# Linear attention between projection matmuls: two score levels in one place, and an earlier first tile

**Profile.** The page is one execution under the profiler, slowest core; times in us unless marked ns, Lnnn a source line. Parts: engine busy times, 40 slices in busy tenths (PEclk is TensorE's granted clock), DMA queues, the critical chain, the costliest instruction groups (busy, mean ns, idle before and its releaser), DMA issues.

```text
span 1780.7 us, 31506 instructions
## 1 busy us (share of the span) xinstructions
PE 1748.4 (98%) x11517; PEld 1611.5 (90%) x11517; DVE 785.2 (44%) x1641; ACT 504.9 (28%) x1155; POOL 530.5 (30%) x486
## 2 busy tenths in 40 slices
PE   6999999999999999999999999999999999999999
PEld 5999999989999999999899989999999888888887
DVE  7754540455445421111465666652222543454333
ACT  6311110133433310000334444330011443343332
POOL 4256420322232232423555555642332000000000
PEclk8999999999999999999999999999999999999999
DMA  7432211344344332212333342335535665665654
GB/s 257 141 90 71 82 53 40 92 109 110 96 118 130 92 91 79 79 55 75 86 111 92 104 124 86 108 121 154 161 103 164 198 231 163 217 215 164 200 166 136
DMA packets 246130, 220.84 MB, mean 124 GB/s; under 512 B 26018, under 2 KB 210676, under 8 KB 244596
## 3 DMA queue, kind: packets, MB, share of 16 engines
q1 hardware_dynamic: 171828, 176.68, 31.7%
q10 hardware_dynamic: 74232, 43.23, 8.9%
HBM read 169.71 MB, written 52.24 MB: 125 GB/s over the span
## 4 chain that ended last, share of the span: by engine, by line
PE 90%; DVE 3%; ACT 2%; DMA 1%; issue 1%; ACTq 1%; POOL 1%; SPq 0%; DVEq 0%; POOLq 0%
PE p L1855 19%; PE p L1857 18%; PE p L1856 18%; PE p L1946 7%; PE p L1950 7%; PE p L1948 7%; PE p L593 1%; DVE far_q L1156 1%; PE p L1890 1%; PE p L1889 1%; PE p L1891 1%; PE p L621 1%; PE p L920 1%; PE p L605 1%; PE p L933 1%
## 5 line engine op out<-in xcount | busy, mean ns | idle before, releaser
L1855 PE MATMUL p<-x_hi,w_lo 128*128 128x384 f32 x2016 | 697.4, 346 | 0.0
L1857 PE MATMUL p<-x_hi,w_hi 128*128 128x384 f32 x2016 | 676.3, 335 | 0.0
L1856 PE MATMUL p<-x_lo,w_hi 128*128 128x384 f32 x2016 | 675.0, 335 | 0.0
L1855 PEld LDWEIGHTS p<-x_hi,w_lo 128*128 128x128 f32 x2016 | 379.1, 188 | 18.7 <-issue 13.5
L549 POOL TENSOR_TENSOR w_hi<-raw,small 128x512 fp32r<-128x512 f32 x164 | 173.5, 1058 | 718.8 <-PE p L1857 702.7
L1856 PEld LDWEIGHTS p<-x_lo,w_hi 128*128 128x128 f32 x2016 | 379.5, 188 | 0.2
L1857 PEld LDWEIGHTS p<-x_hi,w_hi 128*128 128x128 f32 x2016 | 378.9, 188 | 0.0
L2157 DVE TENSOR_TENSOR w_lo<-raw,w_hi 128x512 fp32r<-128x512 f32 x192 | 132.2, 691 | 207.1 <-ACT w_hi L1803 207.1
L553 POOL TENSOR_TENSOR w_lo<-raw,w_hi 128x512 fp32r<-128x512 f32 x164 | 215.9, 1316 | 12.9
L1803 ACT ACTIVATE w_hi<-raw 128x512 fp32r<-128x512 f32 x192 | 120.8, 631 | 242.8 <-PE p L1950 215.2
L1946 PE MATMUL p<-w_hi,x_lo 128*128 128x512 f32 x570 | 160.2, 389 | 0.8 <-DVE w_lo L2157 0.8
(11 more groups left out here) (191 smaller groups left out, 1728.9 us busy)
## 6 DMA issues: line engine op xcount, KB each, us to landing
raw<-in_w_out SPq DMA_DIRECT2D x192, 256.0 KB, 3.4
raw<-in_w_in SPq DMA_DIRECT2D x164, 256.0 KB, 4.3
h_t<-xn SPq DMA_DIRECT2D x126, 192.0 KB, 1.9
work<-h_t SPq DMA_DIRECT2D x24, 384.0 KB, 6.3
out<-work SPq DMA_DIRECT2D x36, 256.0 KB, 4.5
work<-h_t ACTq DMA_DIRECT2D x16, 512.0 KB, 4.6
work<-h_t ACTq DMA_DIRECT2D x32, 256.0 KB, 3.9
work<-in_x_prompt SPq DMA_DIRECT2D x32, 256.0 KB, 5.1
```

What stands on the lines that cost most here:

```text
L1855: pe.matmul(out, w_lo[:, k, :], x_hi[:, k, tok], start=(k == 0), stop=False)
L1856: pe.matmul(out, w_hi[:, k, :], x_lo[:, k, tok], start=False, stop=False)
L1857: mm = pe.matmul(out, w_hi[:, k, :], x_hi[:, k, tok], start=False, stop=(k == KT - 1))
```

**Starting point.**

| what | value |
|---|---|
| median of 3 runs | 1782.55 us (1779.71 to 1783.87) |
| profiled execution, its own time | 1782.52 us |
| its span in the trace | 1780.7 us |
| TensorE matmul busy | 1748.4 us (98%) |
| VectorE busy | 785.2 us (44%) |
| ScalarE busy | 504.9 us (28%) |
| GpSimd busy | 530.5 us (30%) |
| share of TensorE in the chain that ended last | 90% |
| granted TensorE clock, mean | 0.995 |

**Task.**

```python
def step(S, inp):
    qc, kc, vc, ac = inp
    bcum = jnp.cumsum(ac, axis=1)
    diff = bcum[:, :, None] - bcum[:, None, :]
    decay = jnp.exp(jnp.where(causal[None, :, :, None, None], diff, -jnp.inf))
    att = jnp.einsum('bijhd,bjhd->bhij', qc[:, :, None] * decay, kc)
    o = (jnp.einsum('bhij,bjhe->bihe', att, vc)
         + jnp.einsum('bihd,bhde->bihe', qc * jnp.exp(bcum), S))
    blast = bcum[:, -1]
    S = (jnp.exp(blast)[..., None] * S
         + jnp.einsum('bjhd,bjhe->bhde', kc * jnp.exp(blast[:, None] - bcum), vc))
    return S, o
```

**Change tried.** The second and third level are multiplied at one step of the item (39, and 41 in the first tile), where they had a step each (33 and 39; 37 and 42). The first level moves from step 26 to 27, keys from 19 to 20, values stay at 28. In the first tile all stages move to lower steps. The two levels of the running streams are issued together at step 34 (before: 28 and 33), with their diagonal and keys one step later. ScalarE prepares the first linear tile (loads and the table of functions) inside the last cached sequence, and VectorE's clearing of the buffers waits for two transposes in place of the last stores.

```diff
--- before.py
+++ after.py
@@ -957,16 +957,16 @@
 
             logits, values, diagonal, keys, level, outputs, _ = linear_stages(pe, t)
             if first:
-                steps = (9, 20, 23, 33, 47)
-                quarters = (31, 37, 42)
+                steps = (3, 17, 21, 29, 47)
+                together = 41
             else:
-                steps = (4, 16, 19, 28, 47)
-                quarters = (26, 33, 39)
+                steps = (4, 16, 20, 28, 47)
+                together = 39
             stages = dict(zip(steps, (logits, diagonal, keys, values, outputs)))
             if not first:
                 stages[11] = linear_stages(pe, t - 1)[-1]
-            for i, step in enumerate(quarters):
-                stages[step] = lambda i=i: level(i)
+            stages[28 if first else 27] = lambda: level(0)
+            stages[together] = lambda: [level(i) for i in range(1, len(LEVELS))]
             return stages
 
         class linear_act:
@@ -995,11 +995,12 @@
 
             def first(self):
                 act = self.act
-                act.wait_ge(sl_ini, 3)
+                act.wait_ge(sb_new, DEC_BATCH)
                 for n in range(NG):
                     act.wait_ge(s_store[n], 16 * (J_ATT + (GV0 - GQ0) // P))
+                self.load(0)
                 act.dma_start(l_og[:, 0:2], consts[:, 0:2]).then_inc(sl_st, 16)
-                self.load(0)
+                act.preload_act_table_set("natural_log_exp_and_others")
                 act.sem_inc(sl_og, 1)
 
             def exp(self, t, i, out, in_, scale):
@@ -1008,7 +1009,8 @@
             def gates(self, t):
 
                 act = self.act
-                act.preload_act_table_set("natural_log_exp_and_others")
+                if not (type(t) is int and t == 0):
+                    act.preload_act_table_set("natural_log_exp_and_others")
                 act.wait_ge(sl_log, t + 1)
                 for half in range(2):
                     ins = act.activation(l_e[0][:, half * 256:half * 256 + 256], log_bank[half][:, 0:256], ACT.Abs)
@@ -1100,7 +1102,7 @@
 
             def first(self):
                 dve = self.dve
-                dve.wait_ge(sb_w, 16 * 6)
+                dve.wait_ge(sb_xt, 2)
                 dve.memset(far, 0.0)
                 dve.memset(l_s, 0.0).then_inc(sl_ini, 1)
                 dve.memset(l_att, 0.0).then_inc(sl_ini, 1)
@@ -1270,9 +1272,8 @@
 
             def levels(self):
                 logits, values, diagonal, keys, level, _, _ = linear_stages(self.pe, T, dec=True)
-                stages = {2: logits, 13: linear_stages(self.pe, T - 1)[-1], 17: diagonal, 21: keys, 38: values}
-                for i, step in enumerate((28, 33)):
-                    stages[step] = lambda i=i: level(i)
+                stages = {2: logits, 13: linear_stages(self.pe, T - 1)[-1], 18: diagonal, 22: keys, 38: values}
+                stages[34] = lambda: [level(i) for i in range(len(DEC_LEVELS))]
                 return stages
 
             def half(self, h, half):
@@ -1559,7 +1560,7 @@
                 act.dma_start(win_kp, b_ex[0]).then_inc(sb_w, 16)
                 act.dma_start(win_ks[:, CACHE - DEC_SEQ:CACHE, :], b_ex[1]).then_inc(sb_w, 16)
 
-            def sequence(self, b):
+            def sequence(self, b, between=lambda: None):
                 act = self.act
                 more = not (type(b) is int and b == DEC_BATCH - 1)
 
@@ -1578,6 +1579,7 @@
                     act.activation(b_ptc, pb[:, 0:256], ACT.Copy).then_inc(sb_pc, 1)
                     act.wait_ge(sb_pt, 2 * b + 2)
                     act.activation(b_ptn, nb[0:DEC_SEQ, 0:256], ACT.Copy).then_inc(sb_pc, 1)
+                    between()
                     act.wait_ge(sb_av, b + 2)
                     act.activation(b_o[:, :, ds(b * DEC_SEQ, DEC_SEQ)],
                                    ob[:, 0:P].rearrange("p (h n) -> p h n", h=N_HEADS // 2), ACT.Copy)\
@@ -1767,9 +1769,8 @@
             linear.load_lr(0)
             with act.Fori(J_DEC, J_GLA - 1) as j:
                 item(j, nothing, nothing, cached.sequence(j - J_DEC))
-            item(J_GLA - 1, nothing, nothing, cached.sequence(DEC_BATCH - 1))
+            item(J_GLA - 1, nothing, nothing, cached.sequence(DEC_BATCH - 1, linear.first))
             cached.last()
-            linear.first()
             item_late(J_GLA, nothing, item_silu, linear.tile(0))
             with act.Fori(J_GLA + 1, J_GLA + NTP) as j:
                 item_late(j, item_silu, item_silu, linear.tile(j - J_GLA))
```

**After the run.** Run time stayed within half a per cent, down by 0.38%.

The changed kernel takes 1774.44 us (median of 6, 1772.03 to 1775.66) against 1782.17 us (median of 6, 1779.71 to 1783.87): 7.7 us less, a ratio of 0.9962 with a 95% interval of 0.9951 to 0.9972. Its profiled execution took 1773.76 us, and its span is 1772.0 us.

What follows compares the result with a forecast made beforehand. TensorE, busy for 98% of the span, was taken to bound the kernel. Steady tiles 5.0, first tile 3.4 and running streams 0.1 summed to 8.5 us less, for 1774.0 us, range 1769.5 to 1779.5.

Steps and rivals of the forecast that it cites:

- the steady tiles: Seven linear tiles after the first: 0.72 us saved in each, from hidden waits and joined levels, 5.0 us together.
- the first tile: First linear tile: 3.2 us from shorter or vanished waits and 0.2 us from joined levels, 3.4 us together.
- two waits of TensorE: Steady tiles: first level's 0.35 us wait and keys' transposes 0.28 us late, nearly all hidden; counted 0.52 us a tile.
- one break into the stream of large matmuls: Steady tiles: joining two levels removes one entry and one exit on TensorE, 0.2 us a tile.
- strongest way to a slower time: Every tile: GpSimd's weight split beside VectorE's products, late masked copies; TensorE waits 1.7 us, end near 1786 us; slower: 0.05.
- the logits, the diagonal and the first level: First tile: their TensorE waits of 1.0, 0.6 and 0.5 us all go.
- the third level's 2.05 us: First tile: TensorE's wait for the third level, given as 2.1 us, of which half was expected to remain.
- forward by 2 to 6 steps: First tile: stages come forward by this much, while ScalarE's first gate can start some 5 us earlier.
- the joined levels 0.2 us: First tile: multiplying the second and third level together saves 0.2 us.
- Running streams: Running streams: 0.2 us at most, since values follow the joined levels by only four steps; 0.1 us in the sum.
- The path: Whole kernel: TensorE bounds it through all eight linear tiles, and all 8.5 us saved lie on the path.

**Why the prediction was right, and where it was wrong.**

The forecast was 1774.0 us, faster, in a range of 1769.5 to 1779.5; 1774.44 us was measured. The time was right, but the terms that made it up were not: the steady tiles (the seven linear tiles after the first) gave 2.3 us less than forecast and the first tile 2.1 us more. That these misses cancel, and the total comes out within 0.5 us, is luck.

**Main cause.** Most of the measured gain comes from the first linear tile, which is prepared earlier and has most of its stages at lower steps. ScalarE's first gate came 6.5 us after the last cached outputs where it had come 12.5 us after them. With that part alone in the kernel before, the time fell from 1782.01 to 1775.24 us (ratio 0.9966, against 0.9962 for the whole change); with the other part alone (joined levels and stages one step later) it went from 1782.02 to 1780.19 us (0.9993, interval 0.9983 to 1.0002), which is no difference that the runs resolve. By the traces of the two kernels alone the shares are less one-sided: 5.5 us of the first tile, 2.7 of the seven after it and 0.9 of the running streams.

**The step that failed: steady tiles, forecast 5.0 us, measured 2.7 by the traces.** The forecast hid two waits of TensorE behind one more step of work (0.52 us a tile) and, by multiplying the second and third score level in one place, saved one break into the stream of large matmuls (0.2 us a tile), in each of seven tiles. That mechanism worked: the four tiles without a wait for the third level came to 36.3 to 36.4 us, from 37.2, which is 0.8 us each. The other three gained nothing (37.2 to 37.6 us), since TensorE waited 0.77 to 0.88 us for that level. The reason is that GpSimd's split of the next weights into high and low parts ran beside VectorE's products. The forecast had named it as its strongest way to a slower time, at 1.7 us a tile, and then gave it no part of the sum. With the levels joined, the second level's burst no longer stands ahead of the point at which GpSimd may begin that split, so the split starts 0.7 us earlier. The products took 3.02 us in the stalled tiles, and 1.1 us with the split held back by a wait; that one wait took all these stalls away and the kernel to 1769.43 us. With the steady levels apart again and all else as changed, the stalls went too (1773.08 us). With only the stages' part in the kernel before, all seven tiles stalled, and the seven took 1.2 us more than before.

**First tile, forecast 3.4 us, measured 5.5 by the traces.** The direction and the waits were right: the logits, the diagonal and the first level wait no more, and of the third level's 2.05 us, 1.03 are left (half, as forecast). Not every stage came forward by 2 to 6 steps, as the forecast says: the second level went from step 37 back to 41, to join the third, which came forward by one. Two terms are missing in the forecast. Behind the wait of 2.05 us TensorE ran 3.7 us at a granted clock of 0.54, which I missed because the list of waits has no row for it, and which cost 1.4 us; it was not there after the change. And the keys' transposes stopped waiting (0.2 us). With these the sum comes to 5.0 of the 5.5 us. One term has the wrong sign: the forecast gave the joined levels 0.2 us here, but the 1.03 us that are left are again a wait for products beside the split. With the split held back the wait was gone and the tile took 33.42 us instead of 34.65; with only the first tile's part in the kernel before, which keeps the levels apart, it was gone too, and the tile took 33.79.

How much of the 5.5 us is the change's doing is open. In two kernels with the old order of the first tile, the same stretch took 37.00 us (with the third level two steps later) and 37.21 us (with the tile unchanged), and not 40.15, with the logits not waiting and no fall of the clock, even behind a wait of 2.06 us. But 37.2 us can't be called the usual time either. Putting the first tile's part alone into the kernel before took 6.8 us off the median, near the 6.4 us between 40.15 and that kernel's 33.79, and far from the 3.4 us between 37.2 and 33.79. The traced execution of the kernel before took 1782.52 us, near the median of 1782.17; that of the kernel with 37.21 us took 1778.62, below its median of 1780.19.

**Running streams, forecast 0.1 us, measured 0.9.** In the streams, diagonal and keys that go one step later take away waits of about 0.2 us each, the first level's wait was another 0.2, and the joining gave its own 0.2. The forecast had carried the gain of two steps over to the seven tiles and not to here. The copies of the joined levels, which I feared would be late for the values four steps on, were not: TensorE has no such wait.

**The path.** That TensorE sets the time throughout, and that everything saved on it is saved at the end, held: the tail behind the last turned outputs was 0.4 us shorter, and not longer.

**What to carry to other kernels.**

When a stage is moved or joined, look not only at what waits for it but at what the point behind it releases: a burst of half a microsecond here kept GpSimd's weight split out of VectorE's way. One wait that keeps the order outright took the changed kernel from 1774.44 to 1769.43 us. In a forecast, a collision that one tile of the old trace already shows deserves a share of the sum. And compare the stretches of two or more executions before charging a one-time cost in a trace to the code: the old kernel's first tile had 2.9 us that the trace of another kernel with that same tile did not have.

**What was unexpected of the hardware.**

**Which engine stalls is settled by tens of nanoseconds.** These are the three products of one stalled tile of the changed kernel, by shape (columns: engine, names and shapes, busy us and mean ns, idle before):

```profile
L1158 DVE TENSOR_TENSOR far_q<-work,far_q 128x128 f32<-128x128 f32 x1 | 1.4, 1353 | 0.0
L1158 DVE TENSOR_TENSOR far_q<-work,far_q 128x256 f32<-128x256 f32 x1 | 1.3, 1283 | 0.0
L1158 DVE TENSOR_TENSOR far_q<-work,far_q 128x384 f32<-128x384 f32 x1 | 0.6, 554 | 0.0
```

and these are the same three with the split held back:

```profile
L1158 DVE TENSOR_TENSOR far_q<-work,far_q 128x384 f32<-128x384 f32 x1 | 0.6, 553 | 0.0
...
L1158 DVE TENSOR_TENSOR far_q<-work,far_q 128x256 f32<-128x256 f32 x1 | 0.4, 419 | 0.0
L1158 DVE TENSOR_TENSOR far_q<-work,far_q 128x128 f32<-128x128 f32 x1 | 0.3, 285 | 0.0
```

The largest product started alone and took its usual 0.55 us in both. The next began at 956.80 us, 0.04 us after GpSimd's split (956.76 us), and took three times as long; the smallest took 1353 ns where 285 is usual, behind the second split instruction. In the tile before, GpSimd began at 920.40 us and the second product 0.02 us later, and there it was GpSimd's instruction that grew, from 1.04 to 1.35 us, while the second product took 426 ns; the third took 1143 ns. TensorE did not stall in that tile. The Trainium skill, in the page "SBUF — State Buffer", section "SBUF: two separate sides", says that VectorE with two inputs in SBUF and GpSimd take a shared pair of ports as an exclusive lock, which the first to start holds for its whole instruction. The trace agrees that one of the two blocks: in the stalled tile the second product ended 0.3 us after the first split instruction (958.09 and 957.80 us), and the third 0.15 us after the second (959.36 and 959.21 us). Which one loses follows from very little. Three traces have the same code in the steady tiles, 21 tiles in all: three of the changed kernel's tiles stalled, four of the kernel with the first tile's levels joined two steps earlier, and all seven of the kernel before with only the joined levels and later stages. In the 14 that stalled, the split's record begins 0.03 to 0.17 us ahead of the second product's; in the 7 that did not, 0.00 to 0.02 us ahead. It begins first in all of them, so the order of the records alone does not tell who holds the ports. What shifts the two by these hundredths of a microsecond the runs do not show.

**The clock fell after 2 us of idling in one execution and not in another.** The granted clock was 1.00 during the idle time and 0.54 in the 3.7 us behind it, near the lower of TensorE's two levels (1.2 of 2.4 GHz); large matmuls came every 0.32 us where 0.17 is usual. In another kernel, with 2.06 us of idling at the same place it stayed at 1.00. The Trainium skill, in the page "TensorE: Matmul & The Clock Gate", section "What's actually happening", says that the gate goes by how busy the array has recently been; the first trace fits that, and the runs here do not show what set the two apart.

**The start and the time of the clearing vary.** In three traces the code is the same up to the last cached outputs: the kernel before (855.2 us), the same with the third level of the first tile two steps later (856.6), and the same with only the joined levels and later stages (854.8). VectorE's clearing of the buffers, which waits for stores there, began 7.5 us after those outputs in the kernel before, and 6.2 us after them in the two others.
